# Output projection by chunk of tokens: three passes over the slabs of w_o instead of two, and x read back in three transfers

**Trace summary.** The page is one execution under the profiler, slowest core; times in us unless marked ns, Lnnn a source line. Parts: engine busy times, 40 slices in busy tenths (PEclk is TensorE's granted clock), DMA queues, the critical chain, the costliest instruction groups (busy, mean ns, idle before and its releaser), DMA issues. The chain is left out here.

```text
span 3625.0 us, 49878 instructions
## 1 busy us (share of the span) xinstructions
PE 3366.6 (93%) x20860; PEld 3143.9 (87%) x20860; DVE 2355.7 (65%) x3509; ACT 1193.5 (33%) x1849; POOL 676.0 (19%) x274
## 2 busy tenths in 40 slices
PE   7999789889999999999989997898899999999997
PEld 7999769778599999999879996698775999999996
DVE  6776782734377776767787777737334676776766
ACT  5342363433332222222344424533333322212222
POOL 1111131012222212222111111311122212222120
PEclk9999899999999999999999998999999999999998
DMA  4111223212411111111121122322034111111111
GB/s 169 42 42 60 68 87 117 79 38 98 158 63 53 41 47 47 41 53 41 52 78 36 48 66 67 117 94 72 28 134 145 52 41 53 42 47 47 41 54 53
DMA packets 71167, 245.74 MB, mean 68 GB/s; under 512 B 7968, under 2 KB 22560, under 8 KB 65824
## 3 DMA queue, kind: packets, MB, share of 16 engines
q1 hardware_dynamic: 70656, 242.50, 19.6%
q10 hardware_dynamic: 288, 0.06, 0.0%
HBM read 214.20 MB, written 23.04 MB: 65 GB/s over the span
## 5 line engine op out<-in xcount | busy, mean ns | idle before, releaser
L258 PE MATMUL ps<-hh,w_hi 128*128 128x344 f32 (+2 forms) x4320 | 1420.7, 329 | 111.1 <-issue 26.1
L260 PE MATMUL ps<-hh,w_lo 128*128 128x344 f32 (+2 forms) x4320 | 1392.7, 322 | 0.0
L259 PE MATMUL ps<-hl,w_hi 128*128 128x344 f32 (+2 forms) x4320 | 1392.7, 322 | 0.0
L243 POOL TENSOR_TENSOR w_lo<-w_raw,w_hi 128x1024 fp32r<-128x1024 f32 x270 | 675.8, 2504 | 2886.4 <-ACT w_hi L235 2886.4
L258 PEld LDWEIGHTS ps<-hh,w_hi 128*128 128x128 f32 x4320 | 823.7, 191 | 149.4 <-issue 92.3
L259 PEld LDWEIGHTS ps<-hl,w_hi 128*128 128x128 f32 x4320 | 823.8, 191 | 2.4 <-issue 0.2
L260 PEld LDWEIGHTS ps<-hh,w_lo 128*128 128x128 f32 x4320 | 823.0, 191 | 0.0
L2566 DVE TENSOR_TENSOR Y<-Y,ps 128x344 f32<-128x344 f32 x912 | 432.9, 513 | 156.3 <-PE ps L260 156.3
L235 ACT ACTIVATE w_hi<-w_raw 128x1024 fp32r<-128x1024 f32 x296 | 310.6, 1052 | 464.6 <-PE ps L260 396.9
L2362 ACT ACTIVATE f_c<-f_u,cT 128x1032 f32<-128x1032 f32 (+1 forms) x92 | 111.3, 1212 | 670.5 <-DVE f_u L2531 663.9
L259 PE MATMUL ps<-f_glo,w_hi 128*128 128x344 f32 x960 | 308.1, 321 | 0.0
(11 more groups left out here) (352 smaller groups left out, 3972.7 us busy)
## 6 DMA issues: line engine op xcount, KB each, us to landing
w_raw<-in_w_stream SPq DMA_DIRECT2D x296, 512.0 KB, 3.3
out_y_cols<-xT SPq DMA_DIRECT2D x9, 1376.0 KB, 6.5
xT<-out_y_cols SPq DMA_DIRECT2D x2, 4128.0 KB, 15.4
mem_keys<-in_cache_mem_k SPq DMA_DIRECT2D x8, 1024.0 KB, 4.8
mem_values<-in_cache_mem_k SPq DMA_DIRECT2D x8, 1024.0 KB, 5.0
mem_keys<-in_cache_mem_v SPq DMA_DIRECT2D x8, 1024.0 KB, 4.7
mem_values<-in_cache_mem_v SPq DMA_DIRECT2D x8, 1024.0 KB, 4.9
xT<-in_x_cols SPq DMA_DIRECT2D x3, 1376.0 KB, 11.3
```

The source lines that it names most:

```text
L243: nc.gpsimd.tensor_tensor(w_lo[:, SLOT[m], :], w_raw[:, m % RR, :], w_hi[:, SLOT[m], :].bitcast(F32), ALU.subtract).then_inc(lo_done["pool ...
L258: nc.tensor.matmul(out, whi, mhi, start=start, stop=False)
L259: nc.tensor.matmul(out, whi, mlo, start=False, stop=False)
L260: return nc.tensor.matmul(out, wlo, mhi, start=False, stop=stop)
```

**Timings so far.**

- time, median of 3: 3626.07 us
- profiled execution, its own time: 3626.75 us
- span of its profile: 3625.0 us
- TensorE busy: 3366.6 us, 93%
- VectorE busy: 2355.7 us, 65%
- ScalarE busy: 1193.5 us, 33%
- GpSimd busy: 676.0 us, 19%
- granted TensorE clock, mean: 0.975

**Task.**

```python
h = rms_norm(x, g_pre_mix)
attn = sliding_window_attention(h)         # 512 columns
rec  = hgrn2(h)                            # 512 columns
m = concat([attn, rec]) @ w_o              # 1024 x 1024, kind "wo" in the kernel
x = x + rms_norm(m, g_post_mix)            # the "post" norm
q = rms_norm(x, g_pre_x) @ w_xq            # 1024 x 1024, kind "xq"; its norm is the "pre" norm
...                                        # cross attention, w_xo, convolutional gated MLP
```

**Patch.** The units of the output projection run in the order chunk 0 with slabs 0 to 7, chunk 1 with slabs 7 to 0, chunk 2 with slabs 0 to 7. A layer loads 18 slabs of w_o instead of 13 (the three held at a turn are reused). The norms, residual and halves of chunk 0 are placed among the units of chunk 1, those of chunk 1 among the units of chunk 2. x is read back in three transfers, one per chunk, with slab loads between them. The 13 slabs whose low half VectorE makes are now those from the fourth slab of the third pass on, up to the query projection's eighth. Matmuls and elementwise operations are otherwise the same in number.

```diff
-    v += [(("wo", k, 0), S_WO + k) for k in range(KT)] + [(("wo", k, 1), S_WO + k) for k in reversed(range(KT))]
+    v += [(("wo", xo_slab(n), n // KT), S_WO + xo_slab(n)) for n in range(3 * KT)]
...
-              if VISIT[l, "wo", KT - HR, 1] < LOAD_OF.index(m) < VISIT[l, "xq", KT - 1, 1]]
+              if VISIT[l, "wo", 0, 2] < LOAD_OF.index(m) < VISIT[l, "xq", KT - 1, 1]]
...
-                x_in, part_done, out, q_out, sq_ready, acc_used, mean_ready, rt_ready, rt_used, x_ready, hh_ready, hl_ready = (
-                    sem(f"oq_{n}") for n in ("x_in", "part", "out", "q_out", "sq", "acc", "mean", "root", "rt_used", "x", "hh", "hl"))
-                o_passes = [(k, c) for k in range(KT) for c in (0, 1)] + [(k, 2) for k in reversed(range(KT))]
+                x_in = [sem(f"oq_x_in{c}") for c in range(NCH)]
+                part_done, out, q_out, sq_ready, acc_used, mean_ready, rt_ready, rt_used, x_ready, hh_ready, hl_ready = (
+                    sem(f"oq_{n}") for n in ("part", "out", "q_out", "sq", "acc", "mean", "root", "rt_used", "x", "hh", "hl"))
+                o_passes = [(xo_slab(u), u // KT) for u in range(3 * KT)]
                 q_passes = [(k, 0) for k in range(KT)] + [(k, c) for k in reversed(range(KT)) for c in (1, 2)]
                 end = VISIT[l, "xo", 0, 0]
-                MEANS = [("post", 0), ("post", 1), ("pre", 0), ("post", 2), ("pre", 1), ("pre", 2)]
+                MEANS = [("post", 0), ("pre", 0), ("post", 1), ("post", 2), ("pre", 1), ("pre", 2)]
+                SQUARES = [("post", 0, i) for i in range(KT)] + [("post", 1, i) for i in range(5)]
+                SQUARES += [("pre", 0, k) for k in range(4)] + [("post", 1, 5)] + [("pre", 0, k) for k in range(4, KT)]
+                SQUARES += [("post", 1, 6), ("post", 1, 7)] + [("post", 2, i) for i in range(7)]
+                SQUARES += [("pre", 1, k) for k in range(4)] + [("post", 2, 7)] + [("pre", 1, k) for k in range(4, KT)]
+                SQUARES += [("pre", 2, k) for k in range(KT)]
 
                 def cols(c):
                     return slice(C3[c][0], C3[c][0] + C3[c][1])
 
                 def visit(kind, u):
                     k, c = (o_passes if kind == "wo" else q_passes)[u]
-                    return VISIT[l, kind, k, int(c == 2 if kind == "wo" else c > 0)]
+                    return VISIT[l, kind, k, c if kind == "wo" else int(c > 0)]
 
                 def wait_unit(eng, kind, u):
 
                     k, c = (o_passes if kind == "wo" else q_passes)[u]
-                    if kind == "wo" and c == 0:
-                        eng.wait_ge(part_done, k + 1)
-                    elif kind == "xq" and c == 1:
-                        eng.wait_ge(part_done, KT + KT - k)
+                    if kind == "xq" and c == 1:
+                        eng.wait_ge(part_done, KT - k)
...
-                def sums_before(u):
-
-                    return u - sum(i < u for i in (0, 1, 16))
-
-                def pre_sums_before(c, k):
-
-                    return 21 + 7 * c + k - 1
+                def sums_before(event):
+
+                    return sum(e[2] > 0 for e in SQUARES[:SQUARES.index(event)])
+
+                def post(u):
+                    return ("post", u // KT, u % KT)
...
-                        load_slabs(sp, LOAD_OF[VISIT[l, "wo", 4, 0]] + 1)
+                        load_slabs(sp, LOAD_OF[VISIT[l, "wo", 3, 0]] + 1)
                         sp.wait_ge(kept, 1)
-                        sp.dma_start(xT[:], io["y_cols"]).then_inc(x_in, 16)
+                        for c in range(NCH):
+                            sp.dma_start(xT[:, :, cols(c)], io["y_cols"][:, :, cols(c)]).then_inc(x_in[c], 16)
+                            load_slabs(sp, LOAD_OF[VISIT[l, "wo", 3, 0]] + 2 * c + 3)
...
-                            if kind == "post":
-                                pe.wait_ge(acc_used, (sums_before(15), sums_before(16), sums_before(24))[c])
-                            else:
-                                pe.wait_ge(acc_used, pre_sums_before(c + 1, 1))
+                            pe.wait_ge(acc_used, sums_before((kind, c, KT - 1)) + 1)
...
                         sample_probs()
                         unit("wo", 7)
                         unit("wo", 8)
+                        mean(0)
                         sample_values()
                         for u in range(9, 16):
                             unit("wo", u)
-                        mean(0)
+                        mean(1)
                         pe.wait_ge(so_lo, 1)
                         unit("wo", 16)
-                        mean(1)
+                        mean(2)
                         for u in range(17, 24):
                             unit("wo", u)
                         pe.wait_ge(hl_ready, 1)
-                        for u in (0, 1, 2):
+                        unit("xq", 0)
+                        mean(3)
+                        for u in (1, 2, 3):
                             unit("xq", u)
-                        mean(2)
-                        unit("xq", 3)
-                        mean(3)
+                        mean(4)
                         for u in (4, 5, 6, 7):
                             unit("xq", u)
                         pe.wait_ge(hl_ready, 2)
...
+                        evacuate_and_split(range(4))
+                        act.wait_ge(neg_s, 1)
+                        act_c(nc.scalar.activation(prow[:], prow[:], ACT.Exp, bias=st[:, 1:2], accum_out=st[:, 3:4]))
+                        nc.scalar.activation(st[:, 4:5], st[:, 2:3], ACT.Exp).then_inc(exp_s, 1)
+                        evacuate_and_split(range(4, 9))
                         root(0)
-                        for u in range(16, 24):
-                            evacuate(u)
-                            split_hi(act, fits_after(visit("wo", u) + 1))
-                            if u == 16:
-                                root(1)
-                            if u == 20:
-                                high(0)
-                        squares(0)
-                        split_hi(act, fits_after(VISIT[l, "xq", 1, 0] + 1))
+                        act.wait_ge(so_s, 1)
+                        nc.scalar.activation(hh[:, 0:G, SEQ:T], so[:].rearrange("p (j b) -> p j b", j=G), ACT.Copy)\
+                            .then_inc(so_hi, 1)
+                        evacuate_and_split(range(9, 12))
+                        high(0)
+                        evacuate_and_split([12])
+                        squares(0, range(4))
+                        evacuate_and_split([13])
+                        squares(0, range(4, KT))
+                        evacuate_and_split([14, 15])
+                        root(1)
+                        evacuate_and_split([16])
                         root(2)
+                        evacuate_and_split(range(17, 22))
+                        high(1)
+                        evacuate_and_split([22])
+                        squares(1, range(4))
+                        evacuate_and_split([23])
+                        squares(1, range(4, KT))
+                        split_hi(act, fits_after(VISIT[l, "xq", 0, 0] + 1))
+                        root(3)
                         split_hi(act, fits_after(VISIT[l, "xq", 2, 0] + 1))
-                        root(3)
-                        high(1)
+                        root(4)
                         split_hi(act, fits_after(VISIT[l, "xq", 4, 0] + 1))
-                        squares(1)
                         high(2)
-                        squares(2)
+                        squares(2, range(KT))
                         split_hi(act, fits_after(VISIT[l, "xq", 7, 0] + 1))
...
-                            dve.wait_ge(out, 24 if c == 2 else 16)
+                            dve.wait_ge(out, KT * c + KT)
...
-                        add_post(8)
+                        root(0)
                         dve.wait_ge(so_hi, 1)
                         nc.vector.tensor_tensor(hl[:, 0:G, SEQ:T], heads(so[:]), hh[:, 0:G, SEQ:T].bitcast(F32), ALU.subtract)\
                             .then_inc(so_lo, 1)
-                        for u in range(9, 16):
-                            add_post(u)
-                        root(0)
+                        normalise(0)
+                        add_post(9)
+                        residual(0, range(0, 4))
+                        add_post(10)
+                        residual(0, range(4, 8))
+                        add_post(11)
+                        low(0, range(0, 4))
+                        add_post(12)
+                        low(0, range(4, 8))
+                        add_pre(0, range(1, 4))
+                        add_post(13)
+                        add_pre(0, range(4, KT))
+                        add_post(14)
+                        add_post(15)
+                        scale(1)
                         low_slab(0)
-                        normalise(0)
+                        root(2)
+                        normalise(2)
```

(110 more changed lines are left out.)

**Effect.** Run time stayed within half a per cent, up by 0.34%.

The changed kernel took 3638.57 us (median of 8 runs, 3632.67 to 3644.54) against 3625.89 us for the kernel before (8 runs, 3623.14 to 3631.02): 12.7 us more, a ratio of 1.0034 with a 95% interval of 1.0024 to 1.0043. It is slower.

The account below looks back on a forecast made before the run. TensorE was taken to bound the kernel, held up by VectorE where the change acts. Per layer 10 to 11 us saved, less 2 us of new waits: two layers of about 8.5 us, 17 off 3626, giving 3609 us (3595 to 3624).

Parts of the forecast that it names:

- That VectorE is nearly idle while chunk 1's units run: Output projection, chunk 1's units: VectorE busy 2.79 us of 20, room for chunk 0's estimated 16 to 20 us per layer.
- About 8 of 13 us of waits saved per layer: Third chunk and query units: about 8 of TensorE's 13 us of waits per layer would go as VectorE work leaves.
- 2 to 3 us of the clock given back per layer: Third chunk and query units: TensorE's gaps cost clock; closing them would save about 2 to 3 us per layer.
- Five more slabs, just enough, with 2 us of new waits: First pass: a slab needed every 4.1 us, supplied every 3.5; x shares the queue, 2 us of new waits per layer.
- The way to the other side: First pass: x's 15.4 us delay slab loads; each layer gains 10, loses 15.4, about 3637 us; slower by over 0.2%: 0.08.

**Why the prediction was wrong.**

The forecast was 3609 us (3595 to 3624), a gain of 17 us. The measured time was 3638.6 us against 3625.9 us, a loss of 12.7 us (ratio 1.0034, 1.0024 to 1.0043).

**Main cause.** The moved work met two things where it was put, and TensorE lost more there (7.2 us per layer in the first two passes and 5.1 us in the third) than it won in the query units (4.3 us). First, VectorE's norm of chunk 0 now runs while GpSimd makes low halves of slabs for the second pass, and the two engines block each other; VectorE's adds for chunk 0 end late, and TensorE needs them ahead of unit 16. With those low halves made by VectorE, 3.6 and 4.0 of the 7.2 us went away; a wait of 2.5 us for the same adds stayed. Second, ScalarE's copy of the last output unit out of PSUM now stands in its queue behind squares of chunk 1 that wait for VectorE, and TensorE waited 11.3 and 11.6 us for it, where it had waited 0.9 us. With that unit evacuated first the third pass gained 5.4 and 5.8 us. With both edits the kernel took 3628.2 us against 3628.1 us for the kernel before, ratio 0.9996 (0.9987 to 1.0005): within that interval this accounts for the whole loss, and in the stage for 13.9 of 16.2 us. Each alone gave back about 5 us (ratios 1.0019 and 1.0021).

**That VectorE is nearly idle while chunk 1's units run: read rightly, used wrongly.** It was busy 2.79 us of 20 there, and the amount of work that left the crowded stretch was estimated well (16 to 20 us; VectorE's busy time from unit 16 on fell by 17.6 us). But three passes ask for five slabs from GpSimd in the stretch that receives it, and VectorE's durations were taken from stretches where GpSimd did nothing. In the changed kernel single residuals over 128x384 took 2.75 us beside a GpSimd low half, against a median of 0.61 us, and GpSimd's low halves took up to 4.08 us against 2.40 us. In sum VectorE was busy 101.0 us in the stage of layer 0 with the same work for which it needed 90.5 us before. With the low halves moved off GpSimd, no residual took more than 0.63 us. The Trainium skill ("SBUF — State Buffer", section "Who interferes with whom"; SBUF is the on-chip memory) states that a VectorE instruction with two inputs in SBUF contends with a GpSimd instruction that reads SBUF, that such contention is an exclusive lock, and that the order of issue decides which of the two blocks. The trace agrees: it is single instructions that take 2.1 us longer, not all of them a little. A low half of GpSimd ran from 606.45 to 609.24 us, and the residual that began at 606.91 us ended at 609.65 us, 0.4 us behind it.

**About 8 of 13 us of waits saved per layer: failed, and this is the larger step.** The wait for VectorE's low halves did fall, from 12.7 to 5.8 us in layer 0, and the stretch of query units gained 4.3 us. But all of TensorE's waits in the stage rose from 15.4 to 20.6 us. The sum counted the work that leaves VectorE's crowded stretch and took for granted that TensorE's waits follow from the amount of work. They follow from the order of three in-order queues: ScalarE's copies stand behind squares, squares behind VectorE's adds, adds behind low halves and norms. When one wait was taken away, the next in the chain came out: with the last unit evacuated first the third pass gained 5.4 us and the query units lost 2.4 us; with the high halves of chunk 0 made one unit later a wait of 3.5 us became one of 6.5 us, and the kernel took 3648.9 us; with both causes removed and the third pass's order turned as well, a wait of 5.9 us ahead of the first query unit fell to 1.05 us and one of 9.1 us came up three units later, and the kernel took 3633.9 us. Even with both causes removed TensorE still waited 14.1 us for VectorE's low halves in layer 0, about the 12.7 us of before. So no version tried was faster than the kernel before; whether some order gains is open.

**2 to 3 us of the clock given back per layer: wrong in sign.** The granted clock fell in layer 0's first two passes from 0.97 to 0.93 and in the query units from 0.97 to 0.90; only in the third pass it rose, from 0.90 to 0.92. From 660 to 680 us it was 0.74, between the two levels of 1.2 and 2.4 GHz, around the 11.3 us wait, and 0.85 from 620 to 640 us behind the 3.5 us wait. The first query unit took 6.1 us behind the 11.3 us wait (666.50 to 672.62) and 4.3 us where the wait ahead of it was only 1.05 us: there the wait cost its own length and 1.8 us more. The slow clock behind the 3.5 us wait cost nothing of its own. Unit 15 took 7.1 us (620.41 to 627.51), but the mean behind it needed an add of VectorE that ended at 627.46 us; with x read back in one transfer TensorE was back at full clock sooner there, and it waited 1.34 us for that add, with the stretch from unit 15 to the mean as long (7.12 against 7.10 us).

**Five more slabs, just enough, with 2 us of new waits: right about the stream, wrong about where it hurts.** The first pass had no wait: TensorE was busy 20.00 of 20 us twice in a row. The slabs hurt in the second pass, because GpSimd makes their low halves beside VectorE's norm: of the 7.2 us per layer lost there (81.2 against 74.0 us), 3.6 and 4.0 us went away when VectorE made them.

**The way to the other side** that was named, that x's 15.4 us push the slab loads back, gave 3637 us. That is near the measured time by luck, as its mechanism did not occur. x in one transfer instead of three took 3640.5 us, ratio 1.0041 (1.0027 to 1.0055), not to be told from the change.

**What to carry to other kernels.**

Before work is moved into an engine's idle time, look at what the other engines do in that stretch after the change. Two-input VectorE work beside two-input GpSimd work is not priced by durations from a stretch where GpSimd rests. With in-order engines that hand buffers to each other, ask for each wait of the bottleneck engine what stands ahead of the releasing instruction in its queue; a copy that frees the bottleneck's result belongs ahead of work that itself waits. And when a wait is removed, expect the next one in the chain to appear: here 2.4 us of the 5.4 us gained in the third pass were lost again in the query units.

**What the runs showed of the hardware that was not expected.**

GpSimd and VectorE block each other by whole instructions: VectorE's 128x384 two-input operations took 2.75 us instead of 0.61 us, GpSimd's 128x1024 subtraction up to 4.08 us instead of 2.40 us. The one of 4.08 us began at 597.76 us, while a VectorE operation with two inputs ran until 599.57 us; that operation, begun first, took 3.35 us, as it does without GpSimd beside it.

The same wait can cost the clock or not. With the second pass's low halves on VectorE, TensorE waited 2.54 us at the same place in both layers. The mean and unit 16 behind it took 5.0 us in layer 0 (627.05 to 632.07) and 3.65 us in layer 1 (2429.76 to 2433.41); the mean's own matmul records took 1.65 us in layer 0 and 0.91 us in layer 1. This fits the wider spread of the changed kernel (3632.67 to 3644.54 us against 3623.14 to 3631.02 us before), which has more such waits; that link is argued, not shown.
